# Attention probabilities and the last merged chunk: transposed by VectorE and carried through DRAM instead of by TensorE

**Profile.** How to read it: one execution, slowest core, us unless ns; L and a number is a source line. 1 busy time by engine, 2 the same in 40 slices (tenths; PEclk the granted TensorE clock), 3 DMA queues, 4 the chain that set the end, 5 groups by cost and what they waited for, 6 DMA issues and landing times.

```text
span 777.7 us, 10493 instructions
## 1 busy us (share of the span) xinstructions
PE 774.0 (100%) x3640; PEld 651.0 (84%) x3640; DVE 504.5 (65%) x703; ACT 423.4 (54%) x693; POOL 95.9 (12%) x160
## 2 busy tenths in 40 slices
PE   9999999999999999999999999999999999999998
PEld 9988888888888888888888888888888888888887
DVE  6779779778776755578556456565555467765553
ACT  7856565676663644555546554554576334443331
POOL 4305133322221000000000003001100011100000
PEclk9999999999999999999999999999999999999999
DMA  9997799988888665666655558767776887775653
GB/s 295 271 344 218 239 268 292 257 252 246 264 243 243 183 198 164 191 191 179 193 166 164 165 161 260 200 195 200 206 223 201 296 228 241 239 217 194 198 187 122
DMA packets 86938, 171.00 MB, mean 220 GB/s; under 512 B 6576, under 2 KB 14576, under 8 KB 86640
## 3 DMA queue, kind: packets, MB, share of 16 engines
q1 hardware_dynamic: 80752, 152.06, 64.7%
q0 software_dynamic: 5856, 18.09, 8.2%
q10 hardware_dynamic: 288, 0.30, 0.1%
HBM read 159.29 MB, written 11.14 MB: 219 GB/s over the span
## 4 chain that ended last, share of the span: by engine, by line
PE 93%; DMA 3%; DVE 1%; ACT 1%; SPq 0%; issue 0%
PE ps L677 30%; PE ps L678 29%; PE ps L679 29%; DMA raw<-in_w_in 3%; DVE lo L1205 1%; ACT hi L956 1%; PE ps L767 0%; PE ps L873 0%; PE ps L871 0%; PE ps L872 0%; SPq L427 0%; PE ps L775 0%; PE ps L755 0%; PE ps L768 0%; PE ps L769 0%
## 5 line engine op out<-in xcount | busy, mean ns | idle before, releaser
L1205 DVE TENSOR_TENSOR lo<-raw,hi 128x1024 fp32r<-128x1024 f32 (+2 forms) x279 | 333.9, 1201 | 242.0 <-ACT hi L956 241.3
L956 ACT ACTIVATE hi<-raw 128x1024 fp32r<-128x1024 f32 (+2 forms) x277 | 287.0, 1040 | 300.6 <-PE ps L679 268.2
L677 PE MATMUL ps<-hi,hT_hi 128*128 128x512 f32 (+1 forms) x912 | 354.5, 389 | 0.1
L678 PE MATMUL ps<-lo,hT_hi 128*128 128x512 f32 (+1 forms) x912 | 353.0, 387 | 0.0
L679 PE MATMUL ps<-hi,hT_lo 128*128 128x512 f32 (+1 forms) x912 | 352.9, 387 | 0.0
L679 PEld LDWEIGHTS ps<-hi,hT_lo 128*128 128x128 f32 x912 | 171.3, 188 | 34.7
L677 PEld LDWEIGHTS ps<-hi,hT_hi 128*128 128x128 f32 x912 | 171.3, 188 | 33.9 <-issue 0.4
L678 PEld LDWEIGHTS ps<-lo,hT_hi 128*128 128x128 f32 x912 | 171.4, 188 | 33.0
L679 PE MATMUL ps<-hi,ogT_lo 128*128 128x512 f32 x128 | 49.8, 389 | 0.0
L677 PE MATMUL ps<-hi,ogT_hi 128*128 128x512 f32 x128 | 49.8, 389 | 0.0
L678 PE MATMUL ps<-lo,ogT_hi 128*128 128x512 f32 x128 | 49.8, 389 | 0.0
(11 more groups left out here) (186 smaller groups left out, 579.2 us busy)
## 6 DMA issues: line engine op xcount, KB each, us to landing
raw<-in_w_in SPq DMA_DIRECT2D x192, 512.0 KB, 4.1
raw<-in_w_out SPq DMA_DIRECT2D x32, 512.0 KB, 3.7
raw<-in_w_o_a SPq DMA_DIRECT2D x16, 512.0 KB, 5.9
raw<-in_w_o_b SPq DMA_DIRECT2D x16, 512.0 KB, 4.4
turned<-swapped POOLq DMA_DIRECT2D x11, 512.0 KB, 3.3
raw<-in_w_in SPq DMA_DIRECT2D x13, 384.0 KB, 4.5
v<-turned POOLq DMA_DIRECT2D x32, 128.0 KB, 6.1
raw<-in_w_in SPq DMA_DIRECT2D x8, 336.0 KB, 4.8
```

What stands on the lines that cost most here:

```text
L677: mm(o, a_hi, w_hi[:, j], start=first and j == 0, stop=False)
L678: mm(o, a_hi, w_lo[:, j], start=False, stop=False)
L956: activation(hi[:, slot, :, 0:width], raw[:, slot, :, 0:width], ACT.Copy).then_inc(hi_ready, 1)
L1205: tt(lo[:, slot, :, 0:width], raw[:, slot, :, 0:width], hi[:, slot, :, 0:width].bitcast(F32), ALU.subtract).then_inc(lo_ready, 1)
```

**Timings so far.**

| | before |
|---|---|
| median of 3 runs | 779.83 us |
| the profiled execution: own time, span | 779.7 us, 777.7 us |
| PE (matmul) busy | 774.0 us |
| DVE, ACT busy | 504.5 us, 423.4 us |
| POOL busy | 95.9 us |
| chain that ended last | PE 93%, DMA 3%, DVE 1%, ACT 1% |
| mean DMA rate over the span | 220 GB/s |

**Computes.**

```python
h = rms_norm(x); proj = h @ w_in                       # split into both branches and their gates
p_a = softmax(masked qa.ka, top 64 keys of the indexer) # branch A: 8 heads of 128
oa  = p_a @ va
p   = softmax(causal qb.kb, two maps per head)          # branch B: 4 heads, values of 256
ob  = rms_norm((p[0] - lam * p[1]) @ vb)
ya  = (oa * silu(ga)) @ w_o_a;  yb = (ob * silu(gb)) @ w_o_b
merged = sigmoid(ma) * ya + sigmoid(mb) * yb
out = x + merged @ w_out
```

**Change tried.** The transposes on TensorE are gone. VectorE turns each head's probabilities by 32 x 32 blocks into a new buffer, GpSimd's queue writes them to DRAM and reads them back with the blocks exchanged (one transfer out, four in), and ScalarE copies them from there to where the values' matmuls read them. The values of a branch A head now stand two heads behind its scores, those of a branch B head in the following head's fourth unit; their sums go to the PSUM banks that the transposes used. The gating and the moves of the gated heads come correspondingly later. The fourth merged chunk takes the way of the first three, and the output projection's first two column chunks are worked in turn: six units of each, then the last two of each. Residuals follow that order.

```diff
+RESIDUALS = (2 * CK - 2, 2 * CK, 3 * CK)
+OUT_UNITS = tuple((n, i) for part in (range(CK - 2), range(CK - 2, CK)) for n in range(2) for i in part)
...
-TURNS = (1, 4, 2 * 8 + 1, 3 * 8 + 7)
+TURNS = (1, 9, 3 * 8, 4 * 8 + 7)
+TAKE_UP = (5, 6, 7, 8, 10, 11, 14, 15)
...
+        masked, probs, probsT = [piece(0), piece(1)], [piece(2), piece(3)], [piece(4), piece(5)]
+        pT_hi = [piece(4, work_r), piece(5, work_r)]
+        probs_turned, probs_landing = piece(6), piece(7)
+        probs_home = nc.dram_tensor("probs", (2, P, QB_COLS), F32, kind="Internal").ap()
...
-            with sp.Fori(0, 4) as n:
+            for at, (n, i) in enumerate(OUT_UNITS):
+                load(at % RING, U_W + at, w_out, 2 * i, n * CW)
+            with sp.Fori(2, 4) as n:
                 for i in range(CK):
...
                     to = gated_landing[a][c * BLOCK:(c + 1) * BLOCK, :]
                     pool.dma_start(to.rearrange("j (q n) -> j q n", q=P // BLOCK), rows[c]).then_inc(gated_back[a], 16)
-            for h in range(B_HEADS):
-                if h == 0:
-                    keep_gated(0)
-                    keep_gated(1)
-                if h == 2:
-                    keep_gated(2)
+            def move_probs(k):
+                home = probs_home[k % 2]
+                pool.wait_ge(turned_probs, k + 1)
+                pool.dma_start(home, probs_turned).then_inc(probs_kept, 16)
+                pool.wait_ge(probs_kept, 16 * k + 16)
+                if 0 < k <= A_HEADS:
+                    pool.wait_ge(probsT_ready, k)
+                if k > A_HEADS:
+                    pool.wait_ge(pT_lo_ready, k - A_HEADS)
+                rows = home.rearrange("(q j) (c n) -> c j q n", j=BLOCK, c=P // BLOCK)
+                for c in range(P // BLOCK):
+                    to = probs_landing[c * BLOCK:(c + 1) * BLOCK, :]
+                    pool.dma_start(to.rearrange("j (q n) -> j q n", q=P // BLOCK), rows[c]).then_inc(probs_back, 16)
+            def head_root(h):
                 pool.wait_ge(o_squares, h + 1)
                 root(r_o, ms_o, ss_o, 2 * HD, RT, SUBLN_EPS).then_inc(r_o_ready, 1)
-                if h == 0:
-                    bring_gated(0)
-                    bring_gated(1)
-                if h == 2:
-                    bring_gated(2)
+            for h in range(A_HEADS):
+                move_probs(h)
+            keep_gated(0)
+            bring_gated(0)
+            move_probs(A_HEADS)
+            keep_gated(1)
+            bring_gated(1)
+            move_probs(A_HEADS + 1)
+            head_root(0)
+            move_probs(A_HEADS + 2)
+            head_root(1)
+            keep_gated(2)
+            bring_gated(2)
+            move_probs(A_HEADS + 3)
+            head_root(2)
+            head_root(3)
             keep_gated(3)
             bring_gated(3)
-            for n in range(3):
+            for n in range(4):
                 pool.wait_ge(merged_turned, n + 1)
...
-            def transpose_probs(src, head):
-                for b in range(3):
-                    ins = nc.tensor.transpose(ps[:, T0 + head % 2, b * P:(b + 1) * P].bitcast(F32R),
-                                              src[:, b * P:(b + 1) * P], ident_r[:, :])
-                ins.then_inc(probsT_psum, 1)
...
+            def plain_values(h):
+                pe.wait_ge(probsT_ready, h + 1)
+                if h >= 2:
+                    pe.wait_ge(og_ready, h - 1)
+                weighted_values(probsT[h % 2], T0 + h % 2, h * HD, HD)
...
                     if U_A <= u < U_B:
                         h, step = divmod(u - U_A, 4)
                         if step == 0:
-                            if h < 2:
+                            if h == 0:
                                 pe.wait_ge(idx_relu, IDX_HEADS)
-                                pe.wait_ge(ident_ready, 1)
                                 pe.wait_ge(qkT_ready, 8)
                                 pe.wait_ge(qk_lo_ready, 8)
-                            else:
-                                pe.wait_ge(og_ready, h - 1)
-                            if h > 0:
-                                pe.wait_ge(probsT_ready, h)
-                                weighted_values(probsT[(h - 1) % 2], S0 + (h - 1) % 2, (h - 1) * HD, HD)
+                            if h >= 2:
+                                plain_values(h - 2)
+                                pe.wait_ge(neg_max_ready, h - 1)
                             qk_scores(h, QA + h, KA + h, S0 + h % 2)
-                        if step == 2:
-                            pe.wait_ge(probs_ready, h + 1)
-                            transpose_probs(probs_r[h % 2], h)
-                        if step == 3 and h == A_HEADS - 1:
-                            pe.wait_ge(probsT_ready, h + 1)
-                            weighted_values(probsT[h % 2], S0 + h % 2, h * HD, HD)
                     if U_B <= u < U_OGT:
                         h, step = divmod(u - U_B, 8)
                         if step == 0:
-                            pe.wait_ge(og_ready, A_HEADS + h)
+                            if h < 2:
+                                plain_values(A_HEADS - 2 + h)
                             for n in range(2):
+                                pe.wait_ge(neg_max_ready, A_HEADS - 1 + 2 * h + n)
                                 qk_scores(A_HEADS + 2 * h + n, QB + 2 * h + n, KB + 2 * h + n, S0 + n)
-                        if step == 4:
-                            pe.wait_ge(mixed, h + 1)
-                            transpose_probs(probs_r[0], h)
-                        if step == 5:
-                            if h == 0:
-                                pe.wait_ge(vb_lo_ready, 2)
-                            pe.wait_ge(pT_lo_ready, h + 1)
-                            split_values(pT_hi[h % 2], 2 * h * HD)
+                    if U_B + 8 <= u < U_OGT + 8 and (u - U_B) % 8 == 3:
+                        h = (u - U_B) // 8 - 1
+                        if h == 0:
+                            pe.wait_ge(vb_lo_ready, 2)
+                        pe.wait_ge(pT_lo_ready, h + 1)
+                        pe.wait_ge(og_ready, A_HEADS + h - 1)
+                        split_values(pT_hi[h % 2], T0 + h % 2, 2 * h * HD)
                     w_in_unit(c, i, chunk_bank(c))
-            def last_merged_steps():
-                pe.wait_ge(merged, 4)
-                for half in range(2):
-                    transpose_step(lambda b, r: stage_r[:, r, (2 * half + b) * P:(2 * half + b + 1) * P], T0 + half)
...
-            for n in range(4):
-                for i in range(CK):
-                    if n == 0 and i == 2:
-                        last_merged_steps()
-                    if i == 0:
-                        pe.wait_ge(tail_out, 6 + n + 1)
-                    if n == 0 and i in (0, 4, 6, 7):
-                        pe.wait_ge(split_lo, {0: 20, 4: 22, 6: 23, 7: 24}[i])
-                    if n < 3 or i < CK - RING:
-                        unit(U_W + CK * n + i, i % RING, 2 * i, hT_hi, lo_rows, 2 * (n % 2), i == 0, i == CK - 1)
+            for at, (n, i) in enumerate(OUT_UNITS + tuple((n, i) for n in (2, 3) for i in range(CK))):
+                if i == 0:
+                    pe.wait_ge(tail_out, 6 + n + 1)
+                if n == 0 and i in (0, 4, 6):
+                    pe.wait_ge(split_lo, {0: 20, 4: 22, 6: 24}[i])
+                if n < 3 or i < CK - RING:
+                    unit(U_W + at, at % RING, 2 * i, hT_hi, lo_rows, 2 * (n % 2), i == 0, i == CK - 1)
             last_units()
...
-            def probsT_out(head, buf):
-                act.wait_ge(probsT_psum, head + 1)
-                activation(probsT[buf] if head < A_HEADS else pT_hi[buf], ps[:, T0 + buf, 0:QB_COLS], ACT.Copy).then_inc(probsT_ready, 1)
+            def probsT_out(k):
+                act.wait_ge(probs_back, 64 * k + 64)
+                if k >= 2:
+                    act.wait_ge(heads_psum, k - 1)
+                to = (probsT if k < A_HEADS else pT_hi)[k % 2]
+                activation(probs_by_blocks(to), probs_columns(probs_landing), ACT.Copy).then_inc(probsT_ready, 1)
             for c in range(C_V, C_O):
...
                             exps(h, h % 2, h % 2)
-                        if step == 2:
-                            probsT_out(h, h % 2)
+                        if step == 3 and h > 0:
+                            probsT_out(h - 1)
                     if U_B <= u < U_OGT:
                         h, step = divmod(u - U_B, 8)
                         if u == U_B:
...
                         if step == 0:
                             for n in range(2):
                                 exps(A_HEADS + 2 * h + n, n, n)
-                        if step == 3:
-                            probsT_out(A_HEADS + h, h % 2)
-                        if step == 5:
+                        if u == U_B + 3:
+                            probsT_out(A_HEADS - 1)
+                    if U_B + 8 <= u < U_OGT + 8:
```

(134 more changed lines are left out.)

**Estimate beforehand.** The prediction took TensorE to bound the kernel, busy 774.0 of 777.7 us. Savings of 3.4 us for twelve heads and 0.7 us for the last merged chunk summed to 4.1 us, giving 775.8 us, range 774.2 to 778.0 us.

**Effect.** Faster: a run takes 0.58% less time than it did.

The changed kernel takes 775.23 us (median of 6 runs, 774.77 to 776.79); the kernel before, run beside it, 779.88 us. The ratio is 0.9942, with a 95% interval of 0.9931 to 0.9952: faster by 0.58%, 4.65 us by the medians.

A forecast was written before the change was run, and what follows sets the result against it.

The forecast's parts named there:

- The price of a transpose: On TensorE's chain of waits, the transposes that go and the longer matmuls behind them were said to save 4.1 us.
- a head's three transposes: In TensorE's chain, 0.21 us plus 0.07 us for the matmul behind: 0.28 us a head, 3.4 us for twelve.
- the last merged chunk's eight: Transposes of the last merged chunk on TensorE: 0.63 us and 0.07 us behind them, 0.7 us saved.
- the new order: Matmuls of scores, values and output projection, same in number and shape: their new order was seen to cost nothing.
- five units of twelve matmuls: In branch A, between VectorE's turn and ScalarE's copy: matmuls at 0.23 us each, about 14 us of distance.
- the trip through DRAM: On GpSimd's queue, one store and four loads a head: some 12 us together, from 6.1 us for a load.
- units prepared ahead: Ahead of TensorE: they would take up a landing late by a few microseconds; ScalarE waits 268 us for TensorE.
- The other side: Late round trip holds ScalarE's copy; TensorE runs dry about 0.5 us a head: 781.7 us; slower given chance 0.07.

**Why the prediction was right.**

**The main cause.** The kernel is faster by 4.65 us, because 44 transposes no longer stand in TensorE's unbroken sequence of matmuls. It is shown both ways, by the stretch of the heads, from the first score matmul to the first matmul on the gated heads. With the transposes left out of the old kernel, and nothing in their place, the heads took 237.0 instead of 240.8 us. With three transposes a head put back into the new kernel, read by nobody, they took 240.5 instead of 236.8 us, and the whole kernel 779.46 us, against 780.28 us of the old kernel beside it (ratio 0.999, while the new kernel has 0.9942).

**The price of a transpose was read at the right place.** The prediction said 4.1 us, from the chain of waits: 0.21 us for a head's three transposes, 0.07 us more for the matmul behind them, and 0.7 us for the last merged chunk's eight. The traces gave 3.7 us for the twelve heads' sets (0.31 us a set) and 0.7 us for the chunk, together 4.4 us. The set was mis-sized by 0.03 us: the matmuls after the first one behind it are longer by about a hundredth of a microsecond too (0.23 and 0.24 us in the chain, with 0.227 us on average). The duration of a single transpose, 0.22 to 0.25 us in its row, would have been the wrong price: 44 of them make 10 us, but their spans overlap, eight of them within 0.63 us of the chain. The Trainium skill's page "VectorE: DVE Perf Modes", in "The three transpose paths", gives 390 ns for a 128 x 128 transpose on TensorE, in bf16; 44 at that price would be an estimated 17 us. The measurement decides: a transpose costs this kernel's chain 0.07 us, and the matmuls behind a set another 0.1 us.

**What the prediction left out.** It held the new order for worth nothing. The heads take 236.8 us with the new places and the route and 237.0 us without them, 240.5 and 240.8 us with transposes: 0.2 to 0.3 us go to places and route together in either pair. Part of it can be named: in the old kernel one head's first score matmuls took 0.34 instead of 0.22 us in the chain, waiting for VectorE's gating of an earlier head, and that wait is gone. The rest is at the limit of what the traces resolve.

**The route costs TensorE nothing that shows, with a small margin.** The prediction counted five units of twelve matmuls, about 14 us, between VectorE's turn and ScalarE's copy, and some 12 us for the trip through DRAM, from 6.1 us for a 128 KB load of the same queue. The distance was right: over branch A's eight heads the copy stands 11.9 to 14.2 us behind the start of the turn, 13.5 us in the median. The trip took 10.2 to 12.7 us, 10.5 us in the median. That the sum came so near is partly luck: the store landed in 4.2 us and the loads in 3.4 us (medians), both less than assumed, but the prediction had left out the 0.9 us from the start of the turn to the issue of the store and the 1.6 us in which the first three of the four loads are issued, one after another. The room left, some 2 us by the prediction's figures, is 1.5 to 3.7 us in seven of the eight heads and 0.7 us in the tightest, where a load took 5.6 us. No wait of ScalarE's copy for a transfer shows in the trace, and none of TensorE's weight loads in the heads. The prediction also argued that units prepared ahead would take up a landing late by a few microseconds. No run tried a small delay, but the trace speaks against it: the values' matmuls need the copy itself and follow its end by about 1 us (431.6 to 432.6 us in one head), so a landing later than the room and that 1 us would stop TensorE. The transfers ran at 228 instead of 220 GB/s over the span.

**The other side.** The prediction feared 781.7 us if the data came late by about half a microsecond a head. It didn't happen, but the danger is real: with branch A's values one head behind the scores, and not two, ScalarE's copy waited for the transfers in each of the eight heads, TensorE stopped eight times for up to 9.1 us, and the kernel took 860.59 us.

**What stays open.** The route and the later places were never tried apart, so a small cost of the one could hide behind a small gain of the other; together they are worth 0.2 to 0.3 us. The last merged chunk's part, 0.7 us, was not tried alone either. But the stretch behind the heads is 177.8 us before and 177.1 us in all three kernels that have no transposes there, also in the one that keeps the old order of the output projection; so alternating two of its chunks costs and gives nothing measurable itself.

**What to carry to other kernels.**

Where one engine's sequence has no gaps, price an instruction by what it adds to the chain of waits, itself and the instructions behind it, not by its own duration (here 0.1 us a transpose, all told, and not 0.22 to 0.25 us). Work can be moved from that engine to a longer way over other engines and DRAM at no cost that shows, if its consumer is placed behind the whole trip, the slowest one and not the median; here that took a second head of distance (the copy 11.9 to 14.2 us behind the turn, for a trip of 10.2 to 12.7 us, and 0.7 us to spare in the tightest head). In this kernel a consumer one head too early cost the stalls, 67.1 us, and on top some 18 us that went with the lower clock behind them.

**What the runs showed of the hardware.**

- Three TensorE transposes of 128 x 128 take 0.21 us of the chain together, though each lasts 0.22 to 0.25 us; the first matmul of 512 columns behind them takes 0.30 instead of 0.23 us, also when the transposes wait for nothing and their data is the identity matrix.
- Behind a stall of 8.8 us the granted TensorE clock was 0.50, the 1.2 GHz level, from 402.9 to 406.7 us, and the matmuls of 512 columns followed each other at 0.43 instead of 0.23 us. TensorE worked on without a gap, and from 407.5 to 412.0 us the clock was 1.00, the 2.4 GHz level. Over branch A's heads the mean was 0.80 to 0.82. Of the 85.4 us that the heads of both branches lost to the early values (322.2 instead of 236.8 us), 67.1 us were waiting and the other 18.3 us went with the clock.
- The Trainium skill's page "DMA: Bandwidth & Descriptors", in "Anatomy of one DMA", puts a transfer issued by GpSimd at 2.0 us plus its bytes at 436 GB/s, by which the 192 KB store would be an estimated 2.5 us and a 48 KB load 2.1 us. Here, beside the weight loads, the medians were 4.2 and 3.4 us, up to 6.4 and 5.6 us; the measurement decides.
